# Two transformer blocks in one kernel: residual tiles ahead of weight slots on VectorE and ScalarE, and the ends of value and feed-forward layers reordered

### Which function is being tuned?

```python
# first block (one layer)
h = h + _mixer(_rmsnorm(h, norm_mix_g), ...) # ends in "@ w_out"
h = h + _cross_attn(_rmsnorm(h, norm_x_g), mem, ...) # ends in "@ w_xo"
h = h + _swiglu(_rmsnorm(h, norm_ffn_g), w_gate, w_up, w_down)
h = _rmsnorm(h, norm_final_g)
# second block (two layers)
for layer in range(2):
    hn = rmsnorm(h, norm_mix_g[layer])
    h = h + (sb_moba_mixer(hn, ...) if layer == 0 else fox_mixer(hn, ...))  # q, k, v, attention, @ w_out
    h = h + memory_cross_attention(rmsnorm(h, norm_xa_g[layer]), rmsnorm(mem, ...), w_q, w_kv, w_out)
    h = h + conv_ffn(rmsnorm(h, norm_ffn_g[layer]), w_up, conv_w, conv_b, w_down)
return rmsnorm(h, final_norm_g)
```

### What was edited?

It has five parts. (1) `lo_on_pool`: place 5 of a feed-forward layer is finished by VectorE and not by GpSimd (2 < j becomes 5 < j). (2) TensorE, ab_v and fox_v: the mean squares of tiles 0 to 5 stand together in front of the fourth slot, those of tiles 6 and 7 behind it. (3) ScalarE and VectorE, `residual`: for K = 8 the call of `ahead` moves from in front of tile m to behind it (ScalarE: behind the square; VectorE: a_lo(m) and the sum of squares directly behind h(m), then `ahead`); VectorE keeps one call `ahead(FIRST[name])` in front of the loop, ScalarE has none there. (4) The feed-forward layers' ends: the value layer's weight slots are prepared one or two tiles later. (5) VectorE, f = 21: of the two slots behind the down products, the second is prepared behind b_lo(21).

```diff
--- before.py
+++ after.py
@@ -255,7 +255,7 @@
     if s < FIRST["w_out"] or name[:3] in ("m_q", "m_o"):
         return False
     if name[:3] == "ffn":
-        return j % 3 == 2 and 2 < j < 3 * NF - 1
+        return j % 3 == 2 and 5 < j < 3 * NF - 1
     if name in ("ab_v", "fox_v") and j < 4:
         return False
     if name[:3] in ("ab_", "fox") and name[-2:] != "_o":
@@ -1034,7 +1034,12 @@
                 ins.then_inc(*inc("scores_done", ("s", "moba", p)))
 
             for j in range(4):
-                tok_slot("ab_v", j, A, lambda k: ("a_lo", "mx0", k), sums_mx0)
+                if j == 3:
+                    for k in range(6):
+                        sums_mx0(k)
+                tok_slot("ab_v", j, A, lambda k: ("a_lo", "mx0", k))
+            for k in (6, 7):
+                sums_mx0(k)
             for u in range(20):
                 name, m = unit("ab", u)
                 if u < 16:
@@ -1131,7 +1136,12 @@
                 ins.then_inc(*inc("scores_done", ("s", "fox", p)))
 
             for j in range(4):
-                tok_slot("fox_v", j, A, lambda k: ("a_lo", "mx1", k), lambda k: mean_square("mx1", k))
+                if j == 3:
+                    for k in range(6):
+                        mean_square("mx1", k)
+                tok_slot("fox_v", j, A, lambda k: ("a_lo", "mx1", k))
+            for k in (6, 7):
+                mean_square("mx1", k)
             fm("fox_f", 0, A, lambda k: ("a_lo", "mx1", k))
             for u in range(20):
                 name, m = unit("fox", u)
@@ -1476,9 +1486,12 @@
             def residual(name, tag, g):
                 K, M = SHAPE[name]
                 for m in range(KD):
-                    ahead(FIRST[name] + (m * K + K - 1) // 8)
+                    if K < 8:
+                        ahead(FIRST[name] + (m * K + K - 1) // 8)
                     hi_gained(tag, m, A, H[:, m, :], g, ("h", tag, m))
                     square(tag, m, H[:, m, :], ("h", tag, m))
+                    if K == 8:
+                        ahead(FIRST[name] + m + 1)
                 ahead(FIRST[name] + K * M // 8)
                 ln_exp()
                 if tag[0] == "f":
@@ -1638,8 +1651,8 @@
                     if g_next:
                         hi_gained(tag_next, m, A, H[:, m, :], g_next, ("h", tag_next, m))
                     square(tag_next, m, H[:, m, :], ("h", tag_next, m))
-                    if tag_next in NEXT_V and m in (2, 4, 6):
-                        ahead(SLOT[NEXT_V[tag_next], m // 2 - 1])
+                    if tag_next in NEXT_V and m in (3, 5, 7):
+                        ahead(SLOT[NEXT_V[tag_next], (m - 3) // 2])
                 ahead(SLOT[NEXT_V[tag_next], 3] if tag_next in NEXT_V else s)
                 if g_next:
                     ln_exp()
@@ -2160,13 +2173,20 @@
             def residual(name, tag, g):
 
                 K, M = SHAPE[name]
+                if K == 8:
+                    ahead(FIRST[name])
                 for m in range(KD):
-                    ahead(FIRST[name] + (m * K + K - 1) // 8)
+                    if K < 8:
+                        ahead(FIRST[name] + (m * K + K - 1) // 8)
                     t = (name, m)
                     dve.wait_ge(*at((name, m)))
                     step(v.tensor_tensor(H[:, m, :], H[:, m, :], acc(t)[:, 0:T], ALU.add),
                          ("h", tag, m), ("acc", t), label="h_made")
-                    if m:
+                    if K == 8 and m < KD - 1:
+                        lo_gained(tag, m, A, H[:, m, :], g)
+                        square_sum(tag, m)
+                        ahead(FIRST[name] + m + 1)
+                    elif K < 8 and m:
                         lo_gained(tag, m - 1, A, H[:, m - 1, :], g)
                         square_sum(tag, m - 1)
                 lo_gained(tag, KD - 1, A, H[:, KD - 1, :], g)
@@ -2320,9 +2340,10 @@
                             (FC[:, 2 * (f % 2), :], FC[:, 2 * (f % 2) + 1, :])
                         v.tensor_tensor(FA[:, f % 2, :], src[0], src[1], ALU.mult).then_inc(
                             *inc("ffn_act", ("fa", tag, f)))
-                    for _ in down_after(f):
-                        ahead(s)
-                        s += 1
+                    for n, _ in enumerate(down_after(f)):
+                        if n == 0 or f == NF:
+                            ahead(s + n)
+                    s += len(down_after(f))
                     if name == "ffn0" and f == 9:
                         final_weights()
                     if name == "ffn0" and f == 11:
@@ -2331,6 +2352,8 @@
                         dve.wait_ge(*at(("act_hi", tag, f)))
                         v.tensor_tensor(BL[:, f % 3, :], FA[:, f % 2, :], BH[:, f % 3, :].bitcast(F32),
                                         ALU.subtract).then_inc(*inc("ffn_act_lo", ("act_lo", tag, f)))
+                    if f == NF - 1:
+                        ahead(s - 1)
                 for m in range(KD):
                     if m % 2 == 0:
                         dve.wait_ge(*at((name, "bank", m // 2)))
@@ -2338,10 +2361,12 @@
                          ("h", tag_next, m), label="h_made")
                     if g_next and m:
                         lo_gained(tag_next, m - 1, A, H[:, m - 1, :], g_next)
-                    if tag_next in NEXT_V and m in (2, 4, 6):
-                        ahead(SLOT[NEXT_V[tag_next], m // 2 - 1])
+                    if tag_next in NEXT_V and m in (4, 6):
+                        ahead(SLOT[NEXT_V[tag_next], (m - 4) // 2])
                 if g_next:
                     lo_gained(tag_next, KD - 1, A, H[:, KD - 1, :], g_next)
+                if tag_next in NEXT_V:
+                    ahead(SLOT[NEXT_V[tag_next], 2])
```

### What does the profiler show before the change?

One profiled execution on the slowest core, in us unless ns is written; L12 is line 12 of the kernel. 1 busy time (PEld: TensorE's weight loads), 2 busy tenths in 40 slices (PEclk: granted clock), 3 DMA queues, 4 the chain that ended last, 5 costly groups with the idle time before them and its releaser, 6 DMA issues.

```text
span 1231.6 us, 24057 instructions
## 1 busy us (share of the span) xinstructions
PE 1186.9 (96%) x9792; PEld 1113.3 (90%) x9792; DVE 813.0 (66%) x1448; ACT 656.5 (53%) x1128; POOL 228.1 (19%) x156
## 2 busy tenths in 40 slices
PE   7999999899999999999999999999999989999997
PEld 6888789899999999898888999999889868999997
DVE  4897766754544544667776767777654576776776
ACT  3356546654644444555556555555555556555554
POOL 4030000111123232021010232322112100323230
PEclk9999899999999999999999999999999999999999
DMA  8443334533665656433343566565443442665651
GB/s 319 134 123 103 120 105 141 166 106 131 197 188 173 190 178 193 158 121 120 120 137 121 155 187 189 174 194 163 150 139 111 133 137 86 189 185 177 192 175 44
DMA packets 51661, 188.60 MB, mean 153 GB/s; under 512 B 5728, under 2 KB 5856, under 8 KB 51040
## 3 DMA queue, kind: packets, MB, share of 16 engines
q1 hardware_dynamic: 51552, 187.07, 48.2%
HBM read 186.00 MB, written 1.05 MB: 152 GB/s over the span
## 4 chain that ended last, share of the span: by engine, by line
PE 79%; DVE 9%; ACT 6%; issue 5%; POOL 1%; DMA 0%; DVEq 0%; SPq 0%; ACTq 0%
PE banks L467 60%; PE banks L497 7%; ACT w_hi L1173 3%; DVE w_lo L1740 2%; PE banks L540 1%; PE banks L968 1%; DVE h L2167 1%; PE banks L525 1%; PE banks L982 1%; PE banks L588 1%; ACT squares L1189 1%; PE banks L948 1%; POOL w_lo L2569 1%; PE banks L885 1%; PE banks L862 1%
## 5 line engine op out<-in xcount | busy, mean ns | idle before, releaser
L467 PE MATMUL banks<-a_hi,w_hi 128*128 128x256 f32 x1432 | 412.0, 288 | 9.5 <-DVE a_lo L1752 5.5
L1173 ACT ACTIVATE w_hi<-w_raw 128x1024 fp32r<-128x1024 f32 x313 | 328.4, 1050 | 155.1 <-PE banks L467 155.0
L467 PE MATMUL banks<-a_lo,w_hi 128*128 128x256 f32 x1432 | 405.6, 283 | 0.0
L467 PE MATMUL banks<-a_hi,w_lo 128*128 128x256 f32 x1432 | 405.5, 283 | 0.0
L2569 POOL TENSOR_TENSOR w_lo<-w_raw,w_hi 128x1024 fp32r<-128x1024 f32 x83 | 202.9, 2444 | 854.3 <-ACT w_hi L1173 854.3
L1740 DVE TENSOR_TENSOR w_lo<-w_raw,w_hi 128x1024 fp32r<-128x1024 f32 x230 | 282.5, 1229 | 86.1 <-ACT w_hi L1173 85.0
L467 PEld LDWEIGHTS banks<-a_hi,w_hi 128*128 128x128 f32 x1432 | 275.1, 192 | 13.8 <-DVE a_lo L1752 7.5
L467 PEld LDWEIGHTS banks<-a_lo,w_hi 128*128 128x128 f32 x1432 | 275.2, 192 | 0.5
L467 PEld LDWEIGHTS banks<-a_hi,w_lo 128*128 128x128 f32 x1432 | 275.1, 192 | 0.0
L467 PE MATMUL banks<-b_hi,w_hi 128*128 128x256 f32 x880 | 254.7, 289 | 10.2 <-DVE b_lo L2332 3.4
L467 PE MATMUL banks<-b_lo,w_hi 128*128 128x256 f32 x880 | 249.6, 284 | 0.0
(11 more groups left out here) (392 smaller groups left out, 1314.9 us busy)
## 6 DMA issues: line engine op xcount, KB each, us to landing
w_raw<-in_weights SPq DMA_DIRECT2D x342, 512.0 KB, 3.6
arena<-in_mem SPq DMA_DIRECT2D x2, 1024.0 KB, 8.9
h<-in_x SPq DMA_DIRECT2D x1, 1024.0 KB, 5.0
early<-in_mem SPq DMA_DIRECT2D x1, 1024.0 KB, 14.3
out_h<-h SPq DMA_DIRECT2D x4, 256.0 KB, 2.6
cons<-in_cons SPq DMA_DIRECT2D x1, 546.0 KB, 7.6
arena<-in_late SPq DMA_DIRECT2D x1, 448.0 KB, 4.2
pars<-in_pars SPq DMA_DIRECT2D x1, 290.5 KB, 2.9
```

Source lines behind the costliest of these rows:

```text
L467: ins = mm(out, l, r, start=start and n == 0, stop=stop and n == 2, skip_group_check=check)
L1173: do(WHI[:, ring(n), :], RAW[:, n % RAW_SLOTS, :], ACT.Copy).then_inc(*inc("w_hi_made", ("w_hi", n)))
```

### How fast was the old version?

| | us |
| --- | --- |
| median of 3 runs | 1231.05 |
| the profiled execution | 1233.42 |
| its span, first to last instruction | 1231.6 |
| TensorE busy, matmul | 1186.9 |
| VectorE busy | 813.0 |
| ScalarE busy | 656.5 |
| GpSimd busy | 228.1 |

### What was expected?

TensorE, busy 96% of the span, bounds the kernel; the ring sets each K = 8 residual's end. +7.8 - 1.7 - 2.1 - 0.65 = +3.35 us on 1233.42 gives 1236.8, less 2.37 to the median: 1234.4; range 1229.0 to 1240.0.

### Faster or slower?

The edit hardly moved the run time (+0.47%).

The changed kernel takes 1236.1 us (median of 6 runs, 1235.5 to 1238.4) against 1230.98 us for the kernel before in the same job: ratio 1.0047, 95% interval [1.0032, 1.0062], 5.1 us slower by the medians. The ratios in this document are taken over all runs of both kernels and not from the medians, and differ from the medians' ratio by up to 0.12%. Forecast were 1234.4 us and "slower" with 0.58; the range, 1229.0 to 1240.0, holds the result. The profiled execution took 1235.76 us, its span is 1234.0.

A forecast was written before the change was run, and what follows sets the result against it.

The forecast's parts named there:

- part 1: K = 8 residuals (w_out, x_o, ab_o, fox_o): slot 2 made late, h(1) 2.27 us late; +7.8 us in all.
- the ring: K = 8 residuals: cycle w_lo, h, a_hi, square, w_hi, next w_lo takes 3.4 us against a product's 2.88; not shortened.
- rival (c): First pass of K = 8 residuals: VectorE's w_lo(3) precedes or overlaps GpSimd, clock holds; 0.6 us per residual, 1227.3 us; chance 0.16.
- w_out: +0.7: In w_out: +2.37 us, less 1.7 saved because the last wait shrinks to 1.2 us and the clock stays up.
- The last step of the sum: Whole kernel: from 1236.8 us, like the profiled execution, 2.37 us down to the median, 1234.4 us.
- Part 2: Value layers: ab_v gains 1.7 us by regrouped sums; ffn1's end and fox_v gain 2.1 us.
- Part 3: Place 5 of ffn1 and ffn2, made on VectorE: 0.3 us gained each, 0.65 in all, capped by place 8.
- (a): Residuals: no new clock drop at all; they cost 3 x 2.15 + 0.2, net +2.2, 1233.3 us; chance 0.22.
- (b): Residuals: clock stays up after product 2, falls after the last wait of 2.15 us; net +9.3, 1240.3 us; chance 0.15.
- (d): The change does not do what its name says: the forecast itself for the ring, already in that order; no separate chance.

The follow-up runs named there:

- e1: Changed kernel with ScalarE's call ahead(FIRST) put back in front of tile 0 of each K = 8 residual; 1227.0 us, ratio 0.9955.
- e8: Changed kernel, K = 8 residuals: slot 2's low part made by VectorE instead of GpSimd, VectorE's call ahead of the loop removed; 1230.7 us, ratio 0.9993.
- e10: Kernel before, unchanged, run for a second profiled execution; 1230.9 us.
- e2: Kernel before with only the change's K = 8 residual functions on ScalarE and VectorE; 1240.6 us, ratio 1.0073.
- e12: Changed kernel, unchanged, run for a second profiled execution; 1235.7 us.
- e9: Kernel before with only ScalarE's w_hi of slot m+3 moved ahead of a_hi(m) and square(m) in K = 8 residuals; 1218.9 us, ratio 0.9903.
- e4: Kernel before with only the slot of f = 21 postponed behind b_lo(21) on VectorE; 1230.4 us, ratio 0.9987.
- e3: Kernel before with only the value layers' regrouped sums and moved NEXT_V calls; 1226.1 us, ratio 0.9956.

### Why was the prediction right, and where it was off?

**The mechanism of part 1 was right in each step.** w_hi of slot 2 behind square(0), GpSimd at 295.82 (295.86 forecast), w_lo(3) inside GpSimd's work, 2.53 us (2.5), h(1) at 299.17 (299.3), the ring carrying it to h(7) at 3.4 us per product. h(0) to h(7) grew by 2.2 us without and 2.5 to 2.6 with a clock stretch at product 2; the prediction had 2.32 without and 0.2 for the stretch. In w_out product 2 waited 1.48 us and not 2.0, but h(1) came as late as elsewhere. e1 shows that the missing call is the cause, e8 that half of it is the port. The Trainium skill's "SBUF — State Buffer", section "SBUF: two separate sides", says that VectorE with two SBUF inputs and GpSimd exclude each other for whole instructions; the trace agrees (2.53 us beside GpSimd, 1.18 each without), and rival (c), which needed the opposite, falls. Its price of 0.6 us was too low by its own rows: 298.0 less 297.02 less 0.17 is 0.8, and e8, in which GpSimd holds up neither low part, still lost 1.1 between h(0) and h(7).

**Off was the term "w_out: +0.7".** It was made of +2.37 and a saving of 1.7 us, the clock stretch behind w_out's last wait. In the profile it came as said (+2.2, then -1.6), but e10 shows that the kernel before has that stretch in some executions only, and its median run is like e10. The last step of the sum subtracted 2.37 us to go from the profiled execution to the median, and that difference is largely the same stretch (1.5 us of it, by e10): it was credited twice. Without the credit the residuals are 4 x 2.2 to 4 x 2.37, +8.8 to +9.5, and e2 measured +9.4. The error of the whole forecast is 1.7 us: by e1 the residuals cost 9.1 us where 7.8 was forecast, and the other parts gave 4.1 where 4.45 was. The reason given, that a wait under 1.33 us keeps the clock, was wrong as well: the wait became 1.74 us, and the clock stayed up, in e2 and e12 too.

**Part 2** was right in ab_v (-1.95 for -1.7, 14.3 us for 14.6). At ffn1's end the wait of 0.94 us (1.0 forecast) and the 0.64 for a_lo(0) (0.8) came too, and the profiles give -2.7 for ffn1 and fox_v together, of which 0.26 is place 5: -2.5 for -2.1. That this sum came near is in part luck, for it is made up otherwise. From the rstd in front of ffn1 to fox_v's, e9, with before's code there, is 1.09 us shorter than before, by the missing stretch alone; e4 is 1.21 us shorter and e3 2.27. None of the three has the stretch. So the new order of fox_v gave 1.2 us where 0.4 was forecast, the clock 1.1, and the postponed slot, on which the prediction hung both an earlier start and the clock, only 0.1 by itself: most of the rest of its 1.1 came back as waits for a_lo. That it keeps the clock up isn't shown: e3 and e9 kept it with the wait at 2.07 us.

**Part 3** was right: 0.26 and 0.24 us for 0.3 each, capped at place 8. At place 5 no wait over 0.1 us was left (0.3 forecast); the one at place 6 is 0.57.

**Rivals.** (a), no clock drop, and (b), the drop at the end, don't describe what was seen in the changed kernel: the drops fell behind product 2, in three of the residuals in one execution and in one in the other. What (b) names happened once, behind ab_o in e2; of the 15 last waits of 1.74 to 2.10 us in the changed kernel's two profiles, e1, e2 and e8 it is the only one with a drop behind it. The Trainium skill's "TensorE: Matmul & The Clock Gate", Part 1, ties a fall to a whole idle window. The runs neither bear that out nor give a rule by the wait's length: 1.49 us was followed by a fall in three of six executions, 2.07 by one in four of seven. (d) was right about the ring: the order of the slots was the same as before.

### What carries over to other kernels?

Write the cycle of waits of a loop out before reordering it, and cut it at the operation that waits for something it doesn't need: here w_hi waited behind two operations on h, and moving it in front of them gained 12.3 us, while finishing the tile first gained nothing. When a call in front of a loop is dropped on one engine and kept on another, look for what the first iteration then lacks, and for whose ports its late work meets. What a profile's one execution shows of the clock is not the median's: take a second profile before crediting a stretch at half clock, and don't both credit it and subtract the distance to the median. To price an edit near such a stretch, compare it with an execution that has the edit's place unchanged and lacks the stretch too, as e9 does here.

### Not expected of the hardware

The same wait of 1.49 us in the same kernel was followed by 3.4 us at the 1.2 GHz level in one execution and by none in the next; of 15 waits of 1.74 to 2.10 us one was followed by such a stretch. Under a ring that is slower than TensorE such a stretch costs 0.3 us and not 1.5. GpSimd's w_lo holds up not only VectorE's w_lo of 1024 columns (2.53 us for 1.2) but its a_lo of 256 too: 2.21 us for 0.48, as long as GpSimd was at work.
